# A stick-breaking stage rebuilt around a running-product scan on VectorE

### What does this kernel compute?

```python
def _stick_breaking(q, k, v):                     # 4 heads, 4096 tokens, float32
    ...
    z = jnp.einsum('bhqd,bhkd->bhqk', q_blk, kf) * scale
    before = key_pos[None, :] < q_pos[:, None]
    u = jnp.where(before, jax.nn.log_sigmoid(-z), 0.0)
    rem = lax.cumsum(u, axis=3, reverse=True) - u
    a = jnp.where(before, jnp.exp(jax.nn.log_sigmoid(z) + rem), 0.0)
    return jnp.einsum('bhqk,bhkd->bhqd', a, vf)
```

### What does the change do?

Keys and queries change places. A unit is now 128 queries on the partitions against a block of 512 keys, for the two heads of a pair: 1024 columns, 40 units (8 blocks, 2 pairs, the query tiles that see the block), again 40,960 columns. For each unit:

- TensorE: six score matmuls of 64 rows and 512 columns (three products of high and low parts for each head, straight from qs_hi and qs_lo), on the diagonal two small ones with the mask.
- ScalarE: sigmoid(-z) into `stay` and sigmoid(z) into `a`, each 1024 columns in one instruction.
- VectorE: for each head a scan over 513 columns, backward, `left = left * stay + 0`, started from the carry of the block behind; then the product `a * left` for the even head.
- GpSimd: copies the two ends of the scans into `carry`, then makes the product for the odd head.
- TensorE turns the weights (eight 128x128 transposes), ScalarE copies the turned weights out of PSUM in one instruction, TensorE multiplies them with the values (eight matmuls of 128x64 by 128 columns).

The exponentials, logarithm, splits, triangular sums and carry sums go. Key blocks have three buffers; all eight pieces of w_out are issued behind block 3; the eight DMAs of the queries in `project_own` go. The buffers that `local` reuses for the high part of w_out are laid out anew, and its filler matmuls (L1534) read qs_hi.

```diff
-                sp.wait_ge(qs_lo_done, 2)
-                inputs.load_queries(sp)
...
-KEY_GROUP, KEY_RING = 2, 4
+KEY_TILES, KEY_RING = 4, 3
...
+    def load_block(self, queue, n):
+        block, b = KEY_BLOCKS - 1 - n, n % KEY_RING
         for part in range(2):
+            src = self.A["ks"][part].rearrange("(a p) t -> p a t", p=P)[:, :, block * KEY_BLOCK:(block + 1) * KEY_BLOCK]
+            queue.dma_start(self.keys[b][part].bitcast(F32), src).then_inc(self.kv_in[b], 16)
...
+    Z_RING, G_RING, A_RING, T_RING = 2, 2, 3, 3
...  SP
+                for n in range(2, KEY_BLOCKS):
+                    if n >= KEY_RING:
+                        sp.wait_ge(z_done, units_through(n - KEY_RING))
+                        sp.wait_ge(out_done, units_through(n - KEY_RING))
+                    inputs.load_block(sp, n)
+                    if n == 3:
+                        for k in range(KC):
+                            sp.dma_start(w_out[:, k, :], A["w_out"][:, k, :]).then_inc(w_out_in, 16)
...  ScalarE
+                def take(u):
+                    if u < UNITS:
+                        act.wait_ge(z_done, u + 1)
+                        if u >= G_RING:
+                            act.wait_ge(scanned, HALVES * (u - G_RING + 1))
+                        nc.scalar.activation(stay[u % G_RING][:, :, 0:W], z_ps[:, u % Z_RING], ACT.Sigmoid, scale=-1.0).then_inc(stay_done, 1)
+                        nc.scalar.activation(a[u % A_RING][:], z_ps[:, u % Z_RING], ACT.Sigmoid).then_inc(taken, 1)
+                def keep_turned(u):
+                    act.wait_ge(turned, u + 1)
+                    nc.scalar.activation(a_t[u % T_RING][:], t_ps[:], ACT.Copy).then_inc(a_t_done, 1)
+                take(0)
+                take(1)
+                for u in range(UNITS):
+                    keep_turned(u)
+                    take(u + 2)
...  TensorE
+                def turn(u):
+                    if u:
+                        pe.wait_ge(a_t_done, u)
+                    for r in range(HALVES):
+                        pe.wait_ge(weighed_odd if r else weighed, u + 1)
+                        for t in range(KEY_TILES):
+                            mm = nc.tensor.transpose(t_ps[:, r, t, :], a[u % A_RING][:, r, t * P:(t + 1) * P], ident[:])
+                    mm.then_inc(turned, 1)
+                scores(0)
+                scores(1)
+                for u in range(UNITS):
+                    turn(u)
+                    scores(u + 2)
+                    if u:
+                        output(u - 1)
...  GpSimd
+                for u in range(UNITS):
+                    pool.wait_ge(scanned, HALVES * (u + 1))
+                    nc.gpsimd.tensor_copy(carry[:, m, j, :].unsqueeze(2), left[u % G_RING][:, :, 0:1]).then_inc(carried, 1)
+                    pool.wait_ge(taken, u + 1)
+                    nc.gpsimd.tensor_tensor(w, w, left[u % G_RING][:, 1, 1:], ALU.mult).then_inc(weighed_odd, 1)
...  VectorE
+                    dve.wait_ge(stay_done, u + 1)
+                    if u >= G_RING:
+                        dve.wait_ge(carried, u - G_RING + 1)
+                        dve.wait_ge(weighed, u - G_RING + 1)
+                        dve.wait_ge(weighed_odd, u - G_RING + 1)
...
+                    for r in range(HALVES):
+                        start = 1.0 if first else carry[:, m, j, r:r + 1]
+                        nc.vector.tensor_tensor_scan(l[:, r, ::-1], s[:, r, ::-1], zero[:].to_broadcast([P, W + 1]), start, ALU.mult, ALU.add).then_inc(scanned, 1)
+                    dve.wait_ge(taken, u + 1)
+                    dve.wait_ge(scanned, HALVES * u + 1)
+                    nc.vector.tensor_tensor(w[:, 0, :], w[:, 0, :], l[:, 0, 1:], ALU.mult).then_inc(weighed, 1)
```

More of the change, by code:

```diff
@@ L855, in weight_parts @@
-    def weight_parts(self):
[L857 to L865, removed]
@@ L878, in load_first @@
             queue.dma_start(dst[:], self.A[src]).then_inc(self.const_in, 16)
-        for g in range(2):
-            self.load_group(queue, g)
+        for n in range(2):
+            self.load_block(queue, n)
 class LocalInputs:
@@ L929, in stick @@
-    UNITS = len(units)
[L930 to L935, removed]
+    zs, y, qs_hi, qs_lo = own["zs"], own["y"], own["qs_hi"], own["qs_lo"]
@@ L936, in stick @@
+    HALVES = 2
+    W = KEY_BLOCK
+    units = [(n, a, j) for n in range(KEY_BLOCKS) for a in range(PAIRS) for j in range(OWN - 1, (KEY_BLOCKS - 1 - n) // 2 - 1, -1)]
+    UNITS = len(units)
+    units_through = lambda n: sum(1 for u in units if u[0] <= n)
+    first_of = lambda a, j: min(u for u, unit in enumerate(units) if unit[1:] == (a, j))
+    before_it = lambda u: max(v for v in range(u) if units[v][1:] == units[u][1:])
+    Z_RING, G_RING, A_RING, T_RING = 2, 2, 3, 3
     with ExitStack() as ctx:
@@ new lines, in stick @@
+        stay = [sb(f"stay{b}", [P, HALVES, W + 1]) for b in range(G_RING)]
+        left = [sb(f"left{b}", [P, HALVES, W + 1]) for b in range(G_RING)]
+        a = [sb(f"a{b}", [P, HALVES, W]) for b in range(A_RING)]
+        a_t = [sb(f"a_t{b}", [P, HALVES, KEY_TILES, P]) for b in range(T_RING)]
+        carry, zero = sb("carry", [P, PAIRS, OWN, HALVES]), sb("zero", [P, 1])
+        z_ps, t_ps, o_ps = ps("z_ps", [P, Z_RING, HALVES, W]), ps("t_ps", [P, HALVES, KEY_TILES, P]), ps("o_ps", [P, PAIRS, OWN_TOKENS])
@@ L1241, in _ @@
                 inputs.load_first(sp)
-                for g in range(2, KEY_RING):
-                    inputs.load_group(sp, g)
                 sp.wait_ge(moved, 16 * 3)
@@ L1345, in _, with local @@
                 update_state(3)
-def local(nc, A, own, cols, snap, heads, ident, rounded, later, w_out, w_hi, w_lo, w_out_in):
+def local(nc, A, own, cols, snap, heads, ident, spare, later, w_out, w_hi, w_lo, w_out_in):
     H, D, E = ML_HEADS, ML_DIM, ML_DIM + 1
@@ L1714, in build @@
                 stick(nc, A, own, inputs, w_out, w_out_in, heads)
-            w_out_hi = inputs.weight_parts()
-            with nc.sbuf_tensor("k_w_out_lo", [P, KC, D_MODEL], F32R) as w_out_lo:
-                local(nc, A, own, cols, snap, heads, inputs.ident, inputs.rounded, inputs.raw[:, 0, :], w_out, w_out_hi, w_out_lo, w_out_in)
+            with nc.sbuf_tensor("k_w_out_lo", [P, KC, D_MODEL], F32R) as w_out_lo, nc.sbuf_tensor("k_w_out_hi", [P, 2, D_MODEL], F32R) as more:
+                w_out_hi = inputs.weight_parts() + [more[:, k, :] for k in range(2)]
+                local(nc, A, own, cols, snap, heads, inputs.ident, own["qs_hi"], inputs.later[:], w_out, w_out_hi, w_out_lo, w_out_in)
 def ranges(*parts):
```

286 lines of the change are left out of this document (65 added, 221 removed).

### What did one profiled run look like?

How to read it: one execution, slowest core, us unless ns; L and a number is a source line. 1 busy time by engine, 2 the same in 40 slices (tenths; PEclk the granted TensorE clock), 3 DMA queues, 4 the chain that set the end, 5 groups by cost and what they waited for, 6 DMA issues and landing times. The chain is left out here.

```text
span 1105.7 us, 15200 instructions; the slowest of 8 cores (1087.9 to 1105.7 us)
## 1 busy us (share of the span) xinstructions
PE 1005.2 (91%) x6136; PEld 846.1 (77%) x6136; DVE 594.9 (54%) x959; ACT 453.2 (41%) x782; POOL 104.1 (9%) x128
## 2 busy tenths in 40 slices
PE   1779999999999999998999994799999999976977
PEld 1779999999999999998888894687655444435755
DVE  5556556666666655542563204657765666554521
ACT  3423433434333333332435211157766666662220
POOL 0000000000000000000000002123222222211000
PEclk9899999999999999999889996999999999996989
DMA  3522322232222332232224717936321150005110
GB/s 109 181 77 97 124 80 82 96 101 102 84 97 78 124 104 97 96 106 96 87 91 139 190 59 256 227 85 180 97 76 29 29 102 1 1 13 90 45 49 39
DMA packets 60453, 105.38 MB, mean 95 GB/s; under 512 B 9632, under 2 KB 45344, under 8 KB 57824
## 3 DMA queue, kind: packets, MB, share of 16 engines
q1 hardware_dynamic: 60384, 104.42, 31.2%
HBM read 69.73 MB, written 29.16 MB: 89 GB/s over the span
## 5 line engine op out<-in xcount | busy, mean ns | idle before, releaser
L347 PE MATMUL a_chan_ps<-a_h_hi,a_wc_hi 128*128 128x256 f32 x640 | 186.3, 291 | 11.1 <-DVE a_h_lo L141 8.5
L348 PE MATMUL a_chan_ps<-a_h_lo,a_wc_hi 128*128 128x256 f32 x640 | 182.0, 284 | 0.0
L349 PE MATMUL a_chan_ps<-a_h_hi,a_wc_lo 128*128 128x256 f32 x640 | 181.8, 284 | 0.0
L361 PE MATMUL a_tok_ps<-a_wt_hi,a_h_hi 128*128 128x264 f32 (+1 forms) x512 | 160.1, 313 | 7.4 <-DVE a_wt_lo L383 7.3
L362 PE MATMUL a_tok_ps<-a_wt_lo,a_h_hi 128*128 128x264 f32 (+1 forms) x512 | 159.2, 311 | 0.0
L363 PE MATMUL a_tok_ps<-a_wt_hi,a_h_lo 128*128 128x264 f32 (+1 forms) x512 | 159.1, 311 | 0.0
L347 PEld LDWEIGHTS a_chan_ps<-a_h_hi,a_wc_hi 128*128 128x128 f32 x640 | 123.7, 193 | 12.5 <-DVE a_h_lo L141 9.2
L348 PEld LDWEIGHTS a_chan_ps<-a_h_lo,a_wc_hi 128*128 128x128 f32 x640 | 123.8, 193 | 0.4
L349 PEld LDWEIGHTS a_chan_ps<-a_h_hi,a_wc_lo 128*128 128x128 f32 x640 | 123.6, 193 | 0.0
L361 PEld LDWEIGHTS a_tok_ps<-a_wt_hi,a_h_hi 128*128 128x128 f32 x512 | 97.1, 190 | 8.1 <-DVE a_wt_lo L383 7.8
L1129 DVE SCALAR_TENSOR_TENSOR s_e<-s_e,s_z_ps 128x512 f32<-128x512 f32 (+1 forms) x88 | 56.2, 639 | 79.0 <-ACT s_e L991 78.1
(11 more groups left out here) (254 smaller groups left out, 1816.2 us busy)
## 6 DMA issues: line engine op xcount, KB each, us to landing
a_xt<-in_x_view SPq DMA_DIRECT2D x16, 1024.0 KB, 4.9
tok<-a_tok SPq DMA_DIRECT2D x16, 652.0 KB, 3.0
b_w_raw<-in_w_own SPq DMA_DIRECT2D x20, 512.0 KB, 3.5
i_k_space<-ks SPq DMA_DIRECT2D x32, 256.0 KB, 4.3
km<-a_km_tok SPq DMA_DIRECT2D x16, 384.0 KB, 2.7
r_v<-tok SPq DMA_DIRECT2D x3, 1552.0 KB, 15.7
r_km<-km SPq DMA_DIRECT2D x3, 1536.0 KB, 9.6
ks<-a_ks_hi SPq DMA_DIRECT2D x16, 256.0 KB, 2.6
```

Source lines behind the costliest of these rows:

```text
L347: nc.tensor.matmul(out, wc_hi[:, i, k, :], hi[:, k, :], start=(k == 0), stop=False)
L348: nc.tensor.matmul(out, wc_hi[:, i, k, :], lo[:, k, :], start=False, stop=False)
L349: mm = nc.tensor.matmul(out, wc_lo[:, i, k, :], hi[:, k, :], start=False, stop=(k == KC - 1))
L361: nc.tensor.matmul(out, hi[:, k, t], wt_hi[half][:, k, :], start=(k == 0), stop=False)
```

### How fast was the old version?

| what | before |
|---|---|
| time, median of 3 runs | 1111.4 us (1110.79 to 1114.34) |
| span of the profiled execution, slowest core | 1105.7 us |
| spans of the 8 cores | 1087.9 to 1105.7 us |
| TensorE busy | 1005.2 us (91%) |
| VectorE busy | 594.9 us (54%) |
| ScalarE busy | 453.2 us (41%) |
| GpSimd busy | 104.1 us (9%) |

### What happened to the run time?

Faster: a run takes 7.9% less time than it did.

The changed kernel takes 1026.5 us in the median of five runs. Its four fast runs lie between 1017.7 and 1027.3 us, a fifth, on a die with a lower clock, took 1090.2, and the ratio compares fast runs alone: it is 0.921, 95% interval 0.918 to 0.923, so 88 us of 1111.4 are gone. 78 were forecast.

What follows compares the result with a forecast made beforehand. Old stage bound by a round trip, 6.6 us a unit; new one by the SBUF port VectorE and GpSimd share. First unit done 723.5, 39 more at 4.49, then 4.2: stage ends 902.8, not 980.6; 1111.4 - 77.8 = 1034 (997 to 1062).

Steps and rivals of the forecast that it cites:

- the forecast case: Rewritten stage: VectorE and GpSimd take turns at one SBUF port, 4.5 us a unit; kernel 1034 us, chance 0.60.
- round trip: In a unit: GpSimd's product, transposes, scores, sigmoid; ends near 3.15 us, so it fits under the 4.5 us unit.
- the lock: In a unit: a scan reads two SBUF operands, so it shuts GpSimd out as a product does; 4.5 us a unit.
- the sum of the port: In a unit: VectorE 2.99, GpSimd's copy 0.15 and product 1.22, two handovers of about 0.05; 4.5 us.
- The row that was taken for the lock: Old trace at 1022.99: beside VectorE's 1.28 us product, GpSimd's takes 2.27 instead of 1.26; each waited for the whole other.
- The scan of u+2 is ready 1.3 us early: In a unit: sigmoid ends near 3.15 us, the port's work at 4.5, so VectorE's next scan never waits.
- a scan may slip in ahead of the product: In a unit: if the sigmoid precedes GpSimd's copy, one scan of u+2 goes before the product; the mean stays.
- the second rival: TensorE in the stage: clock falls to its lower level, tiles overlapping; 5.1 us a unit, 1058 us, chance 0.14.
- The cover of key block 4: Stage loads: block 4, behind w_out, ends near 766 us at 217 GB/s, wanted at 768; half rate stalls about 30.
- The first: Rival for the stage: a scan does not shut GpSimd out; 3.7 us a unit, 1003 us, chance 0.18.
- third: Rival for TensorE in the stage: lower clock without overlap of score pairs; 6.3 us a unit, 1105 to 1110, chance 0.03.
- fourth: Rival for TensorE in the stage: lower clock, no tiles overlap; 8.1 us a unit, 1175 us, chance 0.05.

Runs made afterwards that it cites:

- early scores: Changed kernel with TensorE's scores and ScalarE's sigmoids of u+2 put ahead of the transposes and copy of u: ratio 0.905, 1004.6 us.
- The zero in PSUM: Changed kernel with the scan's broadcast zero read from PSUM instead of SBUF and the second pair's own output left out: 995.0 us, single run.
- v_psum_diff_early: Changed kernel with first sigmoid in place in PSUM, no second sigmoid, weights as differences of scan neighbours, u+2's scores and sigmoid first: ratio 0.892, 993.3 us.

### Why was the prediction right, and where it was off?

The time lay in the range, the forecast case was the one that happened, and the size was 10 us short. That the span came so near, 1023.5 instead of 1028, is in part luck: two larger misses nearly cancel, as the stage ended at 884.2 instead of 902.8 and `local` took 14.2 us more. By the steps:

| step of the prediction | put at | measured |
|---|---|---|
| ScalarE, three instructions | 3.06 us | 1.02 + 1.03 + 1.03 = 3.08 |
| scan of 513 columns | 1.23 | 1.22; with a carry 1.285 |
| VectorE alone, scan to scan | 2.99 | 2.97 |
| six scores and their tail | 1.38 + 0.16 | 763.30 - 762.33 = 0.97 |
| outputs | 0.90 | 1.09 shown, tail included |
| GpSimd's share of a unit (product, copy, handovers) | 1.5 | 0.78 where the port alone sets the unit (early scores) |
| VectorE's wait for the sigmoid | none | 22 of 40 units, 25.9 us |
| round trip, product's end to sigmoid's end | 3.15 | 875.87 - 873.19 = 2.7 |
| first unit done | 723.5 | 724.7 |
| from the last product to the end | 4.2 | 884.24 - 880.05 = 4.2 |
| `local` | no change | 14.2 us longer on the slowest core; 3.4 in the mean of two profiles each |

**The mechanism was right**: a scan and GpSimd exclude one another, and that lengthens the unit. The zero in PSUM shows it with one operand changed, and moving the odd product to VectorE, or the even one to GpSimd, goes the way that it says. But the lock sets the period only in turn with the round trip, which the prediction took to be hidden.

**The step that failed is the sum of the port**, 2.99 + 0.15 + 1.22 + 0.1. VectorE's part was exact. GpSimd's part was put at 1.47 us and takes 0.78. Its product takes 1.09 us and not 1.22: the instructions of the earlier trace rows have other shapes (one with a broadcast operand, one of 96 partitions), and which of this makes them dearer no run shows. The copy costs nothing, as it ends with VectorE's product (759.09 + 0.56, against 758.94 + 0.67). And a product that falls between two scans lengthens them by 0.78 us, less than its own 1.09, so the instructions seem to overlap at their ends here too. The row that was taken for the lock hinted at that: GpSimd's 2.27 us were read as its 1.26 behind the whole of VectorE's instruction, but from that instruction's end (1022.99 + 1.28 = 1024.27) to its own (1025.41) are 1.14. The wait for the sigmoid, put at nothing, gives 0.18 us of the 0.69 back. On core 5 39 x (4.49 - 3.98) = 20 us of stage come from both, less 1.2 for the first unit.

**"The scan of u+2 is ready 1.3 us early" failed too.** With GpSimd's share at 0.78 the port's unit shrank under the round trip, and in 22 units the scan waited for the sigmoid. The prediction's remark that a scan may slip in ahead of the product is what every second unit shows; that the mean then stays is wrong by 0.18 us, as the early scores show. The round trip itself was shorter than put, because the scores cost 0.97 and not 1.54: matmuls of 64 rows for the two heads run side by side at full clock. The forecast had allowed this only in the second rival. The Trainium skill, page "TensorEngine Tiling (Array Packing)", section "Available Configurations", lists two tiles of 64 rows; four matmuls that take 0.73 us where 512 columns are 0.23 apart agree with two at a time.

**Edits put at nothing.** The cover of key block 4 was thin by the sum and held: the loads ran at 327 GB/s (`v_psum_diff_early` comes to that block sooner, and on seven of its eight cores TensorE stood there for 3.2 to 4.8 us). `local` as "the same work from new buffers: nothing" failed on the slowest core, and no rival had it: how long the unchanged stage takes goes with how close the neighbours enter it, and the change altered that. What the eight query DMAs were worth in `project_own` was not tried by itself.

**The rivals.** The first is refuted; the second shows in pieces only, a clock of 0.96 on core 5 (167 us of stage) and 0.92 on core 3 (172 us), not 0.5; of the third and fourth nothing shows.

### What carries over to other kernels?

Before giving half of a VectorE step to an idle GpSimd, ask whether VectorE's instructions there read two SBUF operands: if so, as here, GpSimd's product can cost VectorE more (0.78 us) than doing it itself (0.59), and it can lengthen the round trip as well. A broadcast constant counts as an operand, and putting it, or the data, into PSUM took the lock away. And when a stage gets shorter by a different amount on each core, look at the loads of the stage behind it: move them ahead where their buffers are free, and look again whether the stage that now carries them has got longer.

### What did the runs show of the hardware?

- A waiting instruction is shown as a long one on either engine: 2.08 us for GpSimd's 1.09, 3.25 for a pair of scans that alone take 2.46. Busy time of VectorE and GpSimd together is then no measure of work.
- A scan of 513 columns takes 1.22 us beside 0.66 for a product of 512, about twice the time for a column if the 0.16 of the smallest instruction is taken off both. Two scans take 2.46 us with the zero in SBUF or in PSUM.
- How close two neighbouring cores enter `local` goes with its length: 121.8 us when over 10 us apart, 137.7 when under 4.5.
- TensorE can stand still inside a unit, for up to 12.0 us, where the program waits for nothing, and its clock falls behind that; a timeline shows it, as a wait by "issue".
